# Splitting the RMSNorm of the next tile: its scaling pass moved in among the gate matmuls

## What was changed

The RMSNorm of the next tile is cut in two functions. The Squares, the scale and add, and the powers of both blocks are issued ahead of the gates as before; the two scaling copies are issued in the gate loop ahead of the seventh gate group (`which == 0`, `oc == 6`). Stage one keeps the old order through `rms_head`. The last tile has no next tile, so 15 tiles are touched.

```diff
-    def rms_head(blk, xb, xbk, hb, hbk, load=True):
-        if load:
-            rms_load(blk, xb, xbk)
+    def rms_head_a(xb, xbk, hb, hbk):
         ...
         sc.add("pool", lambda e: e.tensor_tensor(out=rs, in0=rs, in1=nh[:, 0:1], op=ALU.pow),
                r=[rsk, "nh"], w=[rsk])
+        return rs, rsk
+
+    def rms_head_b(xb, xbk, hb, hbk, rs, rsk):
         sc.add("act", lambda e: e.activation(out=hb, in_=xb, func=AF.Copy, scale=rs),
                r=[xbk, rsk], w=[hbk])
+
+    def rms_head(blk, xb, xbk, hb, hbk, load=True):
+        if load:
+            rms_load(blk, xb, xbk)
+        rs, rsk = rms_head_a(xb, xbk, hb, hbk)
+        rms_head_b(xb, xbk, hb, hbk, rs, rsk)
...
+    def p3_head_rms_a(t):
+        out = []
+        for b in range(2):
+            ...
+            out.append(rms_head_a(xb, xbk, hb, hbk))
+        return out
+
+    def p3_head_rms_b(t, rss):
+        for b in range(2):
+            ...
+            rms_head_b(xb, xbk, hb, hbk, rss[b][0], rss[b][1])
...
         for which, (t3, tk, coff) in enumerate(((ta3, tak, 1536), (tb3, tbk, 2560))):
             for oc in range(8):
+                if which == 0 and oc == 6 and mid_gates_hook is not None:
+                    mid_gates_hook()
                 ps, pk = next_half()
...
-        def _next_head(nxt=nxt):
+        _rss = []
+
+        def _next_head_a(nxt=nxt, _rss=_rss):
             p3_head_dma(nxt)
-            p3_head_rms(nxt)
-        p3_B(t, pre_gates_hook=_next_head if nxt is not None else None)
+            _rss.extend(p3_head_rms_a(nxt))
+
+        def _next_head_b(nxt=nxt, _rss=_rss):
+            p3_head_rms_b(nxt, _rss)
+        p3_B(t, pre_gates_hook=_next_head_a if nxt is not None else None,
+             mid_gates_hook=_next_head_b if nxt is not None else None)
```

More of the change, by code:

```diff
@@ L700, in p3_head_rms @@
             rms_head(blk, xb, xbk, hb, hbk, load=False)
+    def p3_head_rms_a(t):
+        out = []
+        for b in range(2):
+            blk = t * 2 + b
+            xb, xbk = xb3[blk % 2]
+            hb, hbk = hb3[blk % 2]
+            out.append(rms_head_a(xb, xbk, hb, hbk))
+        return out
+    def p3_head_rms_b(t, rss):
+        for b in range(2):
+            blk = t * 2 + b
+            xb, xbk = xb3[blk % 2]
+            hb, hbk = hb3[blk % 2]
+            rms_head_b(xb, xbk, hb, hbk, rss[b][0], rss[b][1])
     def p3_head_T(t):
@@ L706, in p3_head_T, with p3_B @@
             transposes(hb, hbk, 0, hTt[:, :, b * 128:(b + 1) * 128], sub_key(hT3k, b, 2))
-    def p3_B(t, pre_gates_hook=None):
+    def p3_B(t, pre_gates_hook=None, mid_gates_hook=None):
         tok0 = t * 256
```

## The computation

```python
D_MODEL, BATCH, SEQ = 1024, 8, 4096

def rmsnorm(x, g):
    xf = x.astype(jnp.float32)
    y = xf * lax.rsqrt(jnp.mean(xf * xf, axis=-1, keepdims=True) + EPS)
    return (y * g.astype(jnp.float32)).astype(x.dtype)

    h = rmsnorm(x, norm_g[l])
    proj = jnp.einsum('bsd,de->bse', h, w_in[l])
    q, k, v, z_a, u_b, v_b, z_b, g_a, g_b = jnp.split(proj, pts, axis=-1)
    y_a = stick_breaking_attention(q, k, v) * jax.nn.silu(z_a)      # reshapes left out
    y_b = spatial_gating(jax.nn.gelu(u_b), jax.nn.gelu(v_b), sgu_ln_g[l], sgu_ln_b[l],
                         w_spatial[l], b_spatial[l]) * jax.nn.silu(z_b)
    p_a = jnp.einsum('bse,ed->bsd', y_a, w_up_a[l])
    p_b = jnp.einsum('bse,ed->bsd', y_b, w_up_b[l])
    merged = jax.nn.sigmoid(g_a) * p_a + jax.nn.sigmoid(g_b) * p_b
    x = x + jnp.einsum('bsd,de->bse', merged, w_out[l])
    return rmsnorm(x, final_norm_g)
```

## Baseline

| what | value |
|---|---|
| time, median of 2 runs | 2974.98 us (2967.4 to 2982.57) |
| profiled execution, its own time | 2929.8 us |
| span of its slowest core (core 3) | 2928.3 us |
| spans of the eight cores | 2909.9 to 2928.3 us |
| granted TensorE clock, die 0 and die 1 | 0.922 and 0.929 |
| third stage, 2502 to 2567 us: TensorE busy | 44.77 us of 65 |
| the same: VectorE, ScalarE, GpSimd busy | 28.04, 22.25, 13.93 us |

### Profiler output for the unedited kernel

How to read it: one execution, slowest core, us unless ns; L and a number is a source line. 1 busy time by engine, 2 the same in 40 slices (tenths; PEclk the granted TensorE clock), 3 DMA queues, 4 the chain that set the end, 5 groups by cost and what they waited for, 6 DMA issues and landing times.

```text
span 2928.3 us, 38048 instructions; the slowest of 8 cores (2909.9 to 2928.3 us)
## 1 busy us (share of the span) xinstructions
PE 1977.3 (68%) x11464; PEld 973.1 (33%) x11464; DVE 901.8 (31%) x1833; ACT 1965.7 (67%) x2723; POOL 381.9 (13%) x478
## 2 busy tenths in 40 slices
PE   1999766666666666666666666367767676667776
PEld 0444322222222222222222222245554454455554
DVE  1222222222222222222222223243444444434444
ACT  1554799999999999999999999333333333333332
POOL 2000000000000000000000004521121122211221
PEclk9999999999999999999999999688899988888778
DMA  5223000000000000000000005411111121111111
GB/s 173 66 72 94 1 1 1 1 1 1 1 1 1 1 1 1 1 1 1 1 1 1 1 12 168 147 44 44 44 44 51 51 67 49 44 44 44 44 44 51
DMA packets 28852, 103.49 MB, mean 35 GB/s; under 512 B 3440, under 2 KB 3440, under 8 KB 28656
## 3 DMA queue, kind: packets, MB, share of 16 engines
q1 hardware_dynamic: 28656, 101.08, 10.8%
HBM read 84.29 MB, written 16.78 MB: 35 GB/s over the span
## 4 chain that ended last, share of the span: by engine, by line
ACT 38%; PE 24%; issue 22%; DVE 6%; POOL 5%; DMA 4%; ACTq 1%; SPq 0%; DVEq 0%; POOLq 0%
ACT U L498 15%; ACT U L505 14%; PE lp L357 6%; ACT U L559 4%; PE lp L810 3%; PE ps L810 3%; DMA U<-x 3%; PE lp L904 2%; PE lp L381 2%; POOL st L753 2%; PE lp L482 1%; DMA U<-w_in 1%; DVE U L910 1%; PE lp L295 1%; ACT U L682 1%
## 5 line engine op out<-in xcount | busy, mean ns | idle before, releaser
L505 ACT ACTIVATE U<-U 128x1024 bf16<-128x1024 f32 (+2 forms) x576 | 628.0, 1090 | 0.3
L498 ACT ACTIVATE U<-lp 128x1024 f32<-128x1024 f32 (+2 forms) x576 | 603.6, 1048 | 33.4 <-PE lp L486 30.3
L527 DVE TENSOR_TENSOR U<-U 128x1024 bf16<-128x1024 bf16 (+3 forms) x512 | 339.9, 664 | 865.6 <-ACT U L505 853.9
L559 ACT ACTIVATE U<-lp 128x1024 bf16<-128x1024 f32 (+2 forms) x576 | 604.9, 1050 | 0.5 <-PE lp L546 0.5
L482 PE MATMUL lp<-arena 64*128 64x512 bf16 (+3 forms) x1152 | 225.5, 379 | 378.1 <-ACT U L559 377.1
L540 PE MATMUL lp<-U,cstb 128*128 128x512 bf16 (+3 forms) x1152 | 336.3, 374 | 132.0 <-ACT U L505 130.9
L546 PE MATMUL lp<-U,cstb 128*128 128x512 bf16 (+3 forms) x1088 | 312.8, 370 | 0.0
L917 ACT ACTIVATE U<-U 128x1024 bf16<-128x1024 f32 x32 | 33.8, 1056 | 381.8 <-DVE U L910 381.8
L482 PEld LDWEIGHTS lp<-arena 64*128 64x128 bf16 x1152 | 71.8, 93 | 622.4 <-issue 622.2
L810 PE MATMUL ps<-U,arena 128*128 128x256 bf16 x768 | 118.2, 320 | 196.9 <-ACT U L815 196.9
L573 PE MATMUL ps<-U,arena 128*64 128x512 bf16 x1152 | 245.4, 423 | 1.6 <-ACT U L559 1.6
(11 more groups left out here) (95 smaller groups left out, 2211.5 us busy)
## 6 DMA issues: line engine op xcount, KB each, us to landing
U<-x SPq DMA_DIRECT2D x96, 512.0 KB, 4.4
U<-w_in SPq DMA_DIRECT2D x40, 512.0 KB, 4.7
out<-U SPq DMA_DIRECT2D x32, 512.0 KB, 3.2
U<-w_out SPq DMA_DIRECT2D x8, 512.0 KB, 5.2
U<-w_up_a SPq DMA_DIRECT2D x4, 512.0 KB, 4.7
U<-w_up_b SPq DMA_DIRECT2D x4, 512.0 KB, 4.2
U<-w_in SPq DMA_DIRECT2D x8, 256.0 KB, 4.6
U<-cst SPq DMA_DIRECT2D x1, 640.0 KB, 3.9
```

The source lines that it names most:

```text
L498: sc.add("act", lambda e: e.activation(out=evs, in_=L, func=AF.Exp), r=LPK[u["L"]], w=[ek])
L505: sc.add("act", lambda e: e.activation(out=svs, in_=evs, func=AF.Ln, bias=1.0), r=[ek], w=[sk])
L527: sc.add("dve", lambda e: e.tensor_tensor(out=d3[:, :, cdp:512], in0=dp3[:, :, cdp:512], in1=sp3[:, :, cdp:512], op=ALU.add), r=[dpk, spk] ...
L559: sc.add("act", lambda e: e.activation(out=w3[:, :, c0:512], in_=L, func=AF.Exp), r=LPK[u["L"]], w=[wk])
```

## Timing with the edit

The kernel now needs 4.4% less time.

The changed kernel takes 2798.57 us (median of 11 runs, 2789.98 to 2849.77) where the kernel before takes 2952.09 us (median of 10 runs, 2920.39 to 3013.72). The ratio is 0.9556, 95% interval 0.9536 to 0.9576: 4.4% faster, about 131 us of 2952. Some executions of either kernel take a few per cent longer, with the cores of a die at a lower granted clock; the ratio leaves them out, which is why it is not the ratio of the two medians (0.948). The forecast of 2835 us (2800 to 2868) started from the two times of before that were known then, 2975 us in the median, 23 us above the median of the ten and 45 us above the profiled execution.

The account below looks back on a forecast made before the run. TensorE's gates wait for ScalarE's first Tanh, 13.1 us a tile; ending them 8.1 to 9.8 us earlier gives 122 to 147 us over 15 tiles, taken as 140 us: 2835 us, 2800 to 2868 in 8 cases of 10.

Parts of the forecast that it names:

- The first Tanh: Third stage, ScalarE: first Tanh starts near 2551.8 instead of 2562.74, after two Squares with reads of about 2.3 us.
- The six groups: Gates on TensorE after the first Tanh: six free banks, 5.5 us, or 7.2 us with two groups at half rate.
- The copies: ScalarE's scaling copies: it waits in front of them as before; they start at 2558.4 and end near 2560.7.
- The second wait: TensorE in the gates, after six more groups: released near 2561.2 by the seventh Tanh, which stands behind the copies.
- The last four groups: End of a tile's gates on TensorE, after the seventh Tanh: 3.65 to 5.4 us.
- The gates were to end: Third stage: gates end at 2564.9 to 2566.6 instead of 2574.72, 8.1 to 9.8 us a tile; what follows moves up.
- the upper end: Gain over 15 tiles, 122 to 147 us: shorter idle times favour its upper end, so 140 us was taken.
- The way to end slower that was named: Whole third stage: denser gates lower the granted clock, parts CD and E lose more than gates gain; near 3040 us, slower 0.02.

## Afterwards

### Why the prediction was right, and which term was off

The main cause of the measured 4.4% is the order of ScalarE's queue. In the kernel before, the Tanhs that free TensorE's banks stood behind the scaling copies, the first of which waited 7.82 us for GpSimd's power; with six of them put ahead of the copies, TensorE's wait in front of the gates fell from 196.9 to 71.8 us over 15 tiles. Between the first and the last spatial mixing of the stage it fell by 117.5 us, and that stretch got 126.2 us shorter. The work is unchanged; TensorE's busy time in a tile is 44.57 us before and 44.13 us after.

The Trainium skill, on the page "TensorE: Matmul & The Clock Gate", section "Architectural detail: the array is 16× 32×32, not 1× 128×128", says that ScalarE's queue is a strict first-in, first-out one. The trace agrees: ScalarE sat idle for 7.82 us in front of the first copy while six gate groups lay finished in PSUM.

Point by point, in the two tiles of the changed kernel that were read:

- The first Tanh was put 2.3 us after the first Square, with TensorE following 0.51 us later. It came after 2.08 us, and TensorE 0.50 us later. Right.
- The six groups were put at 5.5 us, or 7.2 us if two of them run at half rate. They took 5.4 us in one tile and 7.1 us in the next. Right, and both occur.
- The copies were said to wait as before, to start 8.95 us after the first Square and to end after 11.2 us. They started after 8.96 us and ended after 11.15 us. Right: they hang on GpSimd, whose two powers for the group LayerNorm alone take 3.26 us, and the change doesn't touch that.
- The second wait, for the seventh Tanh behind the copies, follows from these terms as 1.7 to 3.4 us; it was 3.58 and 1.92 us. The last four groups took 5.3 and 3.65 us, for which 3.65 to 5.4 us was said.
- The gates were to end 8.1 to 9.8 us a tile earlier. They end 16.81 and 15.15 us after the first Square, against 25.16 us before: 8.4 and 10.0 us. The means over the 14 steps with a touched tile, on cores 4 to 7, are 16.1 against 24.9 us, 8.8 us earlier; the step from tile to tile shrank by 8.7 us, so what follows did move up with the gates, as was said.

What was off is the choice within that range. Shorter idle times were said to favour the upper end, hence 140 us, 9.3 us a tile; measured were 8.7 us a tile and, by the ratio, 131 us. The granted clock of a tile did rise, from 0.87 to 0.94, but in both tiles a stretch at the lower of its two rates, 1.2 GHz, was left, and it matters where it falls. On the six groups ahead of the copies it is free: they took 7.1 us instead of 5.4, and all that shrank was the wait for the copies behind them (1.92 us instead of 3.58). On the last four groups, behind the copies, it costs its full length, 5.3 us instead of 3.65. Of the 56 tiles in those steps on cores 4 to 7, 24 ended their gates 15.1 us after the first Square and 32 at 16.4 to 17.0 us, so the later end was the more frequent one. That 2798.57 us came out 36 us under the forecast is no sign of a larger gain: the forecast started from 2975 us, 45 us above the profiled execution of the kernel before.

The way to end slower that was named, a clock pulled down by denser gates, did not come: the clock rose.

The parts were told apart by runs. With the RMSNorm split but its copies left ahead of all gates, the ratio to the kernel before was 0.9897 (about 30 us); with the old RMSNorm moved whole behind six gate groups, 0.9747 (about 74 us, by the 2924 us of before in those runs). Together that would be 3.6%; the change has 4.4%, since with the split less stands ahead of the seventh Tanh: the second wait is 3.58 us in the first tile read, against 8.21 us with the RMSNorm moved whole. With twelve Tanhs ahead of the copies instead of six the ratio was 0.9342 and the second wait was gone, which shows that it belonged to the copies. With 96 useless matmuls keeping TensorE at work in the old wait, the clock rose to 0.955 over the span, above the 0.944 of the changed kernel, and the ratio was only 0.9935: the clock does not explain the gain.

What the prediction took as given is why the copies wait at all. They hang on GpSimd's power, but that power was late because its input, a scale and add of 0.21 us on VectorE, stood in VectorE's queue behind multiplies of the group LayerNorm that waited for GpSimd: in the first tile read its own input was there 2.2 us after the first Square, and it ran after 8.0 us. What an earlier place for it would give was not measured.

### What to carry to other kernels

When an engine waits for an eviction, look at what stands ahead of that eviction in the evicting engine's own queue: an instruction that sits there waiting for a third engine costs everything behind it, and moving it past work that is ready cost nothing here. Follow the wait on to its source, too: the instruction waited for may itself stand in a queue behind something else. How many ready instructions go ahead is to be read from when the wait ends: here both powers were done 9.3 us after the first Square, six Tanhs left 1.9 to 3.6 us of it uncovered, and twelve covered it. Test a theory of the clock by holding the wait and filling it; a higher mean clock is no gain by itself, and a stretch at the lower rate cost time here only where it did not fall into a wait for something else.

### What the runs showed of the hardware that was not expected

When the wait that the stretch at the lower clock rate was read behind goes, the stretch turns up elsewhere. With the 13 us wait filled, a tile had it on four gate groups ahead of the filler (32 matmuls in 5.32 us instead of 3.65), after an idle time of only 2.28 us. Yet the tile with twelve Tanhs ahead, with idle times of 2.84 us ahead of a u group and of 2.34 and 2.14 us around its gates, was granted the full clock throughout. What decides between the two was not tried. In the tiles read, GpSimd took 1.6 us for a power of 8 elements a partition (3.26 us for two) and 0.56 us for one of 1 element, so the four powers that come ahead of the two copies take 4.34 us, most of it within the 5.16 us that ScalarE stands idle.

The granted clock of 0.81, for about 120 us on cores 2 and 3 in the profile of the kernel before, is on none of its other cores and in no profile of the other five kernels. What sets it is open.
